# Joint first norm, closing norm among the recurrent projection's tiles, and gate preparation among the gated projection's tiles

## What was changed

Four things are done. (1) The stage of the first norm is gone. The squares of the context, of the latent tokens and of the latent tokens times `g_final` are summed during the last quarter of the first block's last MLP; `diff_project` takes a joint gain and a joint row from these sums, and no longer squares and sums its input among its first tiles. (2) The closing norm of the differential attention, its turn to channels, the clearing of the edges and the scaling of `x` itself are done by `DiffEnd` beside the tiles of `rw_project`, whose first weights are loaded at the start of the attention. (3) The stage of gate preparation is gone: its matmuls, logarithms and sums are done by `BesideGla` beside the tiles of `gla_project`. (4) The convolution of the last two channel groups moves from `ssm_project` to the first two tiles of `gla_project`. Both projections with work beside them use three pairs of PSUM banks in place of four.

```diff
+class FinalSums:
...
+    def context_tile(self, dve, k):
+        x = self.x2[:, k, 0:CTX]
+        if k == 0:
+            dve.tensor_tensor(self.context, x, x, ALU.mult).then_inc(self.totalled, 1)
+            return
+        if k >= 3:
+            dve.wait_ge(self.totalled, k - 1)
+        dve.tensor_tensor(self.spare[k % 2], x, x, ALU.mult).then_inc(self.bent, 1)
+        dve.wait_ge(self.bent, k)
+        dve.wait_ge(self.totalled, k)
+        dve.tensor_tensor(self.context, self.context, self.spare[k % 2], ALU.add).then_inc(self.totalled, 1)
+    def act(self, act, j, added, count):
+        act.wait_ge(added, count)
+        if j >= 3:
+            act.wait_ge(self.gathered, j - 2)
+        plain, scaled = (self.plain, self.scaled) if j == 0 else self.slots[j % 2]
+        x = self.x2[:, j, CTX:]
+        act.activation(plain, x, ACT.Square)
+        act.activation(scaled, x, ACT.Square, scale=self.g_final(j)).then_inc(self.squared, 1)
+    def dve(self, dve, j):
+        if j >= 1:
+            dve.wait_ge(self.squared, j + 1)
+            if j >= 2:
+                dve.wait_ge(self.gathered, j - 1)
+            plain, scaled = self.slots[j % 2]
+            dve.tensor_tensor(self.plain, self.plain, plain, ALU.add)
+            dve.tensor_tensor(self.scaled, self.scaled, scaled, ALU.add).then_inc(self.gathered, 1)
...
+class TwiceNormed(Affine):
...
+    def high_shift(self, act):
+        super().high_shift(act)
+        act.wait_ge(*self.made)
+    def low(self, dve, ks, given=False):
+        if 0 in ks:
+            dve.wait_ge(*self.made)
+        super().low(dve, ks, given)
+    def columns(self, pe):
+        early = self.blocks - self.late
+        ones = self.kit.const("ones")[:, 0:1]
+        sources = [(self.sums.context, early, 0), (self.sums.plain, self.late, early),
+                   (self.sums.scaled, self.late, self.blocks)]
+        for total, blocks, at in sources:
+            for b in range(blocks):
+                mm = pe.matmul(self.kit.ps[:, 7, at + b:at + b + 1], total[:, b * P:(b + 1) * P], ones, start=True, stop=True)
+        mm.then_inc(self.summed, 1)
...
+    def mean(self, dve):
+        early, n = self.blocks - self.late, self.blocks
+        bank = self.kit.ps[:, 7, :]
+        dve.wait_ge(self.summed, 1)
+        dve.tensor_scalar(self.stat[:, 0:early], bank[:, 0:early], 1.0 / D_MODEL, EPS, ALU.mult, ALU.add)
...
-        return [ps[:, t % 4 * 2 + s, 0:w] for s, (_, w) in enumerate(affine.spans(t in latent_only))]
+        return [ps[:, t % room * 2 + s, 0:w] for s, (_, w) in enumerate(affine.spans(t in latent_only))]
...
-                    if t >= 4:
-                        pe.wait_ge(emptied, t - 3)
+                    if t >= room:
+                        pe.wait_ge(emptied, t - room + 1)
...
+                if first:
+                    first(dve)
...
                 sp.dma_start(axial[:, :], axial_dram).then_inc(loaded, 16)
+                following(sp)
...
-        with ph as block:
-            @block.vector
-            def _(dve):
...
-                    dve.tensor_reduce(stats[:, 4 * b:4 * b + 4], squares[:, b, :].rearrange("p (h n) -> p h n", h=4),
-                                      AX, ALU.add).then_inc(reduced, 1)
...
-        to_channels(kit, "diff_y", y_tok, blocks, y, gain=pack2(slice(PACK2_AT["subln"], PACK2_AT["subln"] + 1)),
-                    early=following)
+class DiffEnd:
...
+    def scalar_first(self, act):
+        for b in range(self.BLOCKS):
+            act.activation(self.squares[:, b, :], self.y_tok[:, b, :], ACT.Square).then_inc(self.squared, 1)
+        act.activation(self.kit.stat[:, 63:64], self.kit.const("ones")[:, 0:1], ACT.Sqrt)
+    def vector_first(self, dve):
+        dve.memset(self.edges[0], 0.0)
+        dve.memset(self.edges[1], 0.0)
+        dve.memset(self.edges[2], 0.0).then_inc(self.cleared, 1)
+        for b in range(self.BLOCKS):
+            dve.wait_ge(self.squared, b + 1)
+            dve.tensor_reduce(self.stats[:, 4 * b:4 * b + 4], self.squares[:, b, :].rearrange("p (h n) -> p h n", h=4),
+                              AX, ALU.add).then_inc(self.reduced, 1)
+        dve.wait_ge(self.reduced, self.BLOCKS)
+        dve.tensor_scalar(self.stats, self.stats, 1.0 / P, 1e-5, ALU.mult, ALU.add).then_inc(self.normed, 1)
+        dve.wait_ge(self.cleared, 1)
+    def scalar_free(self, act, tile):
+        pass
+    def scalar(self, act, tile):
+        if tile == 0:
+            act.wait_ge(self.normed, 1)
+            act.activation(self.stats, self.stats, ACT.Sqrt).then_inc(self.rooted, 1)
+        if tile == 1:
+            act.wait_ge(self.widened, 1)
+            act.activation(self.row, self.kit.ps[:, 7, :], ACT.Copy).then_inc(self.copied, 1)
+        if tile in (5, 7, 9):
+            for b in range(tile - 5, tile - 3):
+                act.wait_ge(self.turned, b + 1)
+                act.activation(self.y[:, 0:4, b * P:(b + 1) * P],
+                               self.kit.ps[:, 6 + b % 2, :].rearrange("p (c n) -> p c n", c=4), ACT.Copy,
+                               scale=self.gain).then_inc(self.taken, 1)
+    def vector(self, dve, tile):
+        if tile == 1:
+            dve.wait_ge(self.rooted, 1)
+            dve.reciprocal(self.stats, self.stats).then_inc(self.reduced, 1)
+            dve.wait_ge(self.reduced, self.BLOCKS + 1)
+            dve.tensor_scalar(self.stats, self.stats, 1.0 - LAM_INIT, None, ALU.mult).then_inc(self.reduced, 1)
+        if 2 <= tile < 5:
+            dve.wait_ge(self.reduced, self.BLOCKS + 2)
+            for b in range(2 * tile - 4, 2 * tile - 2):
+                out = self.y_tok[:, b, :].rearrange("p (h n) -> p h n", h=4)
+                dve.tensor_tensor(out, out, along(self.stats[:, 4 * b:4 * b + 4], P), ALU.mult).then_inc(self.scaled, 1)
+        if 6 <= tile < 10:
+            dve.wait_ge(self.copied, 1)
+            for k in range(2 * tile - 12, 2 * tile - 10):
+                x = self.x_lat[:, k, :]
+                dve.scalar_tensor_tensor(out=x, in0=x, scalar=self.g_final(k), in1=self.row,
+                                         op0=ALU.mult, op1=ALU.mult)
+    def tensor(self, pe, tile):
+        if tile == 0:
+            for b in range(SEQ // P):
+                mm = pe.matmul(self.kit.ps[:, 7, b * P:(b + 1) * P], self.factor[:, b:b + 1].broadcast_to([P, P]),
+                               self.kit.const("ident"), start=True, stop=True)
+            mm.then_inc(self.widened, 1)
+        if tile in (5, 7, 9):
+            for b in range(tile - 5, tile - 3):
+                pe.wait_ge(self.scaled, b + 1)
+                if b == 1:
+                    pe.wait_ge(self.copied, 1)
+                if b >= 2:
+                    pe.wait_ge(self.taken, b - 1)
+                for c in range(4):
+                    mm = pe.transpose(self.kit.ps[:, 6 + b % 2, c * P:(c + 1) * P], self.y_tok[:, b, c * P:(c + 1) * P],
+                                      self.kit.const("ident"))
+                mm.then_inc(self.turned, 1)
...
-        if 0 <= c < 8:
...
+        if 0 <= c < self.HERE:
+            self.channel(dve, c, self.tapped, c)
+    def channel(self, dve, c, tapped, nth):
+        at = CTX + 2 if c >= self.HERE else 0
+        out = self.conv[:, c, at:]
...
+    GROUPS = [(1, 0), (1, 1), (1, 2), (0, 0), (0, 1), (0, 2)]
+    ASKED_AT = {2: (0, 1), 4: (2, 3), 6: (4, 5)}
+    BENT_AT = {4: (0, 1, 2), 6: (3, 4, 5)}
+    SWEPT_AT = {6: (0, 1), 7: (2,), 8: (3, 4), 9: (5,)}
...
+        if tile == 2:
             pe.wait_ge(self.stepped, 1)
+            pe.wait_ge(self.up_loaded, 32)
+        for g in self.ASKED_AT.get(tile, ()):
+            d, n = self.GROUPS[g]
+            if g >= 2:
+                pe.wait_ge(self.logits_taken, g - 1)
+            for q in range(2):
+                mm = pe.matmul(self.kit.ps[:, 6 + g % 2, q * 256:(q + 1) * 256], self.raw[self.low, d, q * P:(q + 1) * P],
+                               self.gd[self.low, n * 256:(n + 1) * 256], start=True, stop=True)
+            mm.then_inc(self.logits, 1)
...
+        for g in self.ASKED_AT.get(tile, ()):
+            d, n = self.GROUPS[g]
+            logs = self.logs.segment(d, n)
+            act.wait_ge(self.logits, g + 1)
+            for q in range(2):
+                ins = act.activation(logs[:, q, :], self.kit.ps[:, 6 + g % 2, q * 256:(q + 1) * 256], ACT.Identity,
+                                     bias=self.cols("gk_b", 1, 2 * d + q))
+            ins.then_inc(self.logits_taken, 1)
+        if tile < 4:
+            for c in (2 * tile, 2 * tile + 1):
+                if c >= 2:
+                    act.wait_ge(self.gated, c - 1)
+                if c >= self.convolution.HERE:
+                    act.wait_ge(self.tapped, 5 * (c - self.convolution.HERE) + 5)
+                own = slice(self.start(c), WS)
+                act.activation(self.tmps[c % 2][:, own], self.conv[:, c, own], ACT.Sigmoid).then_inc(self.bent, 1)
+        for g in self.ASKED_AT.get(tile, ()):
```

(193 more changed lines are left out.)

161 lines of the change are left out of this document (62 added, 99 removed).

## What the kernel has to compute

```python
# end of the first block
    x = x + jnp.square(jax.nn.relu(h @ w_up[l])) @ w_down[l]
    return rms_norm(x, g_final)

# the second block, each layer (x from above, ctx beside it)
    p_lat = _ada(x, norm1, sh1_l, sc1_l) @ w_in      # _ada: rmsnorm(x, g) * (1 + scale) + shift
    p_ctx = _ada(ctx, norm1, sh1_c, sc1_c) @ w_in
    # layer 0: diff_attention on the first 1536 columns, recurrence (rwkv7) on the other 1792
    # layer 1: state-space branch on 1568 columns, gated linear attention on the rest

# diff_attention, closing norm
    o = rmsnorm(o, subln, eps=1e-5) * (1.0 - lam_init)

# state-space branch: convolution of 5 taps over 8 groups of 128 channels, then silu
    xbc = jax.nn.silu(_dwconv_centred(xbc, conv_w, conv_b))

# gated linear attention: gate, then summed within chunks of 64 tokens
    return hk(jax.nn.log_sigmoid(gd @ up + b) / D_GATE_TAU)
    cum = jnp.cumsum(gc, axis=1)
```

## The kernel as it stood

| quantity | before |
| --- | --- |
| time, median of 3 runs | 4200.5 us (4199.56 to 4211.67) |
| time of the profiled execution | 4199.96 us |
| span of the profiled execution | 4197.9 us, 69275 instructions |
| granted TensorE clock, mean | 0.961 |
| TensorE matmul busy (PE) | 3823.1 us (91%) |
| TensorE weight load busy (PEld) | 3159.0 us (75%) |
| VectorE busy (DVE) | 2178.1 us (52%) |
| ScalarE busy (ACT) | 1415.2 us (34%) |
| GpSimd busy (POOL) | 37.6 us (1%) |
| HBM read and written | 318.77 MB, 22.81 MB |

### Profiler output for the unedited kernel

How to read it: one execution, slowest core, us unless ns; L and a number is a source line. 1 busy time by engine, 2 the same in 40 slices (tenths; PEclk the granted TensorE clock), 3 DMA queues, 4 the chain that set the end, 5 groups by cost and what they waited for, 6 DMA issues and landing times. The chain is left out here.

```text
span 4197.9 us, 69275 instructions
## 1 busy us (share of the span) xinstructions
PE 3823.1 (91%) x29032; PEld 3159.0 (75%) x29032; DVE 2178.1 (52%) x3642; ACT 1415.2 (34%) x2570; POOL 37.6 (1%) x49
## 2 busy tenths in 40 slices
PE   8999999999999899988888788899999989579998
PEld 6767777777767777767677677688888888468887
DVE  5675644444866544443556555443343365565444
ACT  3334532222335422232433444232122333453233
POOL 0000000000000000001000000000000000000000
PEclk9999999999999999999999999899999999689999
DMA  5342444433333444421011000212111220012222
GB/s 168 96 101 60 149 144 147 170 121 95 98 83 103 133 160 161 147 75 35 1 51 62 4 4 5 81 61 70 61 61 61 61 63 19 1 37 85 91 90 80
DMA packets 313959, 345.86 MB, mean 82 GB/s; under 512 B 23840, under 2 KB 289728, under 8 KB 307136
## 3 DMA queue, kind: packets, MB, share of 16 engines
q1 hardware_dynamic: 313664, 341.61, 25.6%
HBM read 318.77 MB, written 22.81 MB: 81 GB/s over the span
## 5 line engine op out<-in xcount | busy, mean ns | idle before, releaser
L290 DVE TENSOR_TENSOR weights_lo<-weight_ring,weights_hi 128x1024 fp32r<-128x1024 f32 x371 | 454.5, 1225 | 1298.4 <-ACT weights_hi L286 1298.2
L286 ACT ACTIVATE weights_hi<-weight_ring 128x1024 fp32r<-128x1024 f32 x371 | 392.7, 1059 | 1347.5 <-PE banks L337 1260.4
L337 PE MATMUL banks<-mlp_hidden_hi,weights_hi 128*128 128x512 f32 (+1 forms) x1280 | 478.6, 374 | 3.0 <-DVE mlp_hidden_lo L2415 3.0
L337 PE MATMUL banks<-mlp_hidden_lo,weights_hi 128*128 128x512 f32 (+1 forms) x1280 | 476.8, 372 | 0.0
L337 PE MATMUL banks<-mlp_hidden_hi,weights_lo 128*128 128x512 f32 (+1 forms) x1280 | 476.1, 372 | 0.0
L337 PE MATMUL banks<-normed_hi,weights_hi 128*128 128x258 f32 (+2 forms) x1328 | 444.6, 335 | 18.8 <-DVE diff_project_lo L643 9.3
L337 PE MATMUL banks<-mlp_lo,weights_hi 128*128 128x258 f32 (+2 forms) x1024 | 319.3, 312 | 0.0
L337 PE MATMUL banks<-normed_hi,weights_lo 128*128 128x258 f32 (+1 forms) x928 | 315.4, 340 | 2.7 <-issue 2.7
L337 PEld LDWEIGHTS banks<-normed_hi,weights_hi 128*128 128x128 f32 x1328 | 254.9, 192 | 48.6 <-issue 22.0
L337 PEld LDWEIGHTS banks<-mlp_hidden_hi,weights_hi 128*128 128x128 f32 x1280 | 240.5, 188 | 59.8 <-DVE mlp_hidden_lo L2415 7.6
L337 PEld LDWEIGHTS banks<-mlp_hidden_hi,weights_lo 128*128 128x128 f32 x1280 | 240.3, 188 | 46.6
(11 more groups left out here) (601 smaller groups left out, 7839.0 us busy)
## 6 DMA issues: line engine op xcount, KB each, us to landing
weight_ring<-in_w SPq DMA_DIRECT2D x64, 1024.0 KB, 5.3
mod_chunks<-in_mod_w SPq DMA_DIRECT2D x24, 2048.0 KB, 10.4
weight_ring<-in_w_in SPq DMA_DIRECT2D x42, 1024.0 KB, 5.4
weight_ring<-in_w_up SPq DMA_DIRECT2D x32, 1024.0 KB, 5.8
weight_ring<-in_w_down SPq DMA_DIRECT2D x32, 1024.0 KB, 5.0
weight_ring<-in_w_in SPq DMA_DIRECT2D x52, 512.0 KB, 4.2
weight_ring<-in_w_out SPq DMA_DIRECT2D x16, 1024.0 KB, 5.4
gate_logits_dram<-gates_staged SPq DMA_DIRECT2D x48, 256.0 KB, 4.5
```

Of the source, the lines that this page charges most:

```text
L286: act.activation(self.w_hi[:, t % 2], self._raw(t), ACT.Copy).then_inc(self.w_rounded, 1)
L290: dve.tensor_tensor(self.w_lo[:, t % 2], self._raw(t), self.w_hi[:, t % 2].bitcast(F32), ALU.subtract)\
L337: mm = pe.matmul(bank, a[:, k, :], b[:, k, t0:t0 + w], start=(k == 0 and n == 0), stop=(k == KD - 1 and n == 2))
```

## A guess before measuring

TensorE was taken to wait through stages without large matmuls and to be the limit inside projections. Gains of 12 + 11 + 20 + 5 = 48 us from 4200.5 us gave 4152 us, within 4137 to 4172.

## Measured

Faster: a run takes 1.1% less time than it did.

The changed kernel takes 4155.99 us (median of 4 runs, 4151.72 to 4160.51) where the kernel before takes 4200.37 us in the same comparison. The ratio is 0.989 with a 95% interval of 0.9876 to 0.9903, so 44 us less by the medians. The forecast was 4152 us.

What follows compares the result with a forecast made beforehand.

Steps and rivals of the forecast that it cites:

- first norm: Stage before the differential projection, 17.7 us from first square to first weight split; 12 us taken as gained.
- closing norm: End of the differential attention: 17.0 us to the recurrent projection's first weight split, about 15.8 saved; 11 us taken.
- gate preparation: Stage before the gated scan: 28.7 us, near 31 with the load ahead of it; 20 us taken as gained.
- The rule: A stage that disappears pays its length, less its work's cost to TensorE or the neighbouring stages' first and last steps.
- The sum of 48 us: Gains of 12 + 11 + 20 + 5 us, taken from 4200.5 us to give 4152.5 us.
- The risk named there: At the closing norm: weights loaded ahead may delay the attention's table by a microsecond.
- last convolutions: End of the state-space projection: VectorE ends late by two groups, 7.3 us; 5 us taken as gained.
- where about 1 us was forecast: At the first norm: the last squares and sums lengthen the MLP's tail by about 1 us.
- about 5 us of new waits: Gated projection, three bank pairs: waits expected from ScalarE's bursts after tiles 4 and 6 and VectorE's sums at tiles 6 to 9.
- the 5 us forecast: Gate matmuls, now in TensorE's path: 10.6 us at a clock near 0.5, so about 5 us at full clock.
- ScalarE's burst of some 10 us: Gated projection: ScalarE gets bursts of about 10 us after tiles 4 and 6.
- Slower, by all moved work coming back as waits: Moved ScalarE and VectorE work does not fit under the tiles; turns and gate matmuls add some 10 us: 4210 us; chance 0.02.

## Review

### Why the prediction was right in the sum and wrong in two of its terms

The main cause of the measured 44 us is that TensorE no longer stands through three stages without large matmuls. By the traces, the first norm's stage going gives 18 us, the closing norm's 12 us, and the end of the state-space projection 5 us; the gate preparation's stage gives 30 us, of which the gated projection takes 23 us back. That is 42 us. The spans of the two profiled executions differ by 46.2 us: another 3.9 us come from the last MLP, which the change does not touch, and where a tile of the second projection takes 5.44 us instead of 5.60 in every kernel with the new norms; why is open. With the two norms alone the kernel took 4167.0 us against 4203.2 us of the kernel before on the same chip (31 us by the ratio of runs, 24 to 37), with convolutions and gates alone 4190.2 us (12 us, 8 to 16).

- The rule was that a vanished stage pays its length less what its work costs TensorE and the edges. It held for the closing norm and the convolutions; the first norm gave more than the 17.7 us of its stage, and at the gates the costs were mis-sized. The sum of 48 us came within 4 us of 44, and that is in part luck: the gates gave 13 us less than forecast, the first norm 6 us more, and 3.9 us that nobody counted came from the last MLP.
- The closing norm was put at 11 us and gave 12.4. The 24 turns to channels and four small matmuls fit among the tiles of the recurrent projection with one wait of 1.1 us. The risk named there, that loading weights early delays the attention's table, did not come: TensorE waited 6.4 us for the table before and after.
- The last convolutions were put at 5 us and gave 4.9: TensorE's wait ahead of the gated projection fell from 7.7 to 2.8 us.
- The first norm was put at 12 us and gave 18.1. In the traces of the two kernels the first weight split of `diff_project` comes 13.3 us earlier, in a run that was 1.1 us late when the modulation's last matmuls began. It does so although the sums lengthened the tail of the first block's last MLP: the modulation's copies start 2.1 us later against that mark, where about 1 us was forecast. Another 3.6 us are gained inside the projection: the squares and sums over all of its input no longer stand among its first tiles, the column matmuls run ahead of it where TensorE had to wait anyway, and TensorE ran at half clock for about 2.8 us after its first matmul instead of 4.9. I had counted the stage alone; these parts were not taken out one by one.
- The gate preparation was put at 20 us and gave 7. The stage itself is worth the 30 us that were counted. The term that failed is "about 5 us of new waits" in the projection that takes the work; the waits came to 12.1 us, and half-clock time that was not counted at all cost 6.3 us more. The projection lengthened by 24.9 us in the changed kernel's own trace where 10 were counted. Three sets of gate matmuls cost 6.0 us at full clock, three times 1.99 us, near the 5 us forecast. New waits are 9.35 us, 1.82 us and 0.91 us, and two stretches of matmuls at half clock, of about 6.8 and 5.9 us, cost half of their length, 6.3 us. That makes 24.4 of 24.9 us. With only convolutions and gates moved the projection lengthened by 21.0 us; there the first of the two half-clock stretches is missing.
- Where the long wait came from had been seen only in part. I had named ScalarE's burst of some 10 us (8.9 in the trace) and VectorE's sums, and laid them side by side; they stand in series. VectorE did the sums of two groups, 6.7 us, ahead of scaling the gated projection's tile 6; only then could ScalarE store tile 6, do its burst, and round the weights of tile 9. With the sums placed behind the scaling the wait fell from 9.35 to 2.64 us, and the kernel took 4148.1 us, which by the times alone cannot be told from the changed kernel; with ScalarE's last exponentials and logarithms left out the wait fell to 3.52 us. Part of the burst is two table loads of 1.28 us, one for the exponential and one for the logarithm. The Trainium skill, in "ScalarE: Activation LUTs", section "Table sets: the hidden batching unit", names a set that holds both functions, with one load for the two; in this trace a load stands ahead of each.
- The clock inside the gated projection was left out of the forecast. Its fall to 0.50 (1.2 GHz) behind a pause made a short wait dearer: 1.82 us of waiting were followed by 6.8 us at half clock, about 3.4 us more. The Trainium skill, in "TensorE: Matmul & The Clock Gate", section "A second HAM failure mode: psum-queue depth-cycling", tells of a kernel whose brief idling between groups of matmuls makes the clock go back and forth between its levels; the traces here agree in part, with falls behind 1.82 us and, with the gate matmuls moved behind their tile, behind 0.38 us, but with none behind 1.81 us when only convolutions and gates were moved. Which pause brings the clock down is open.
- Slower, by all moved work coming back as waits, did not happen: three of the four moves kept what they gained, and the fourth gave back 23 us of its 30.

### What to carry to other kernels

When work is put among the tiles of a stage that TensorE limits, follow one tile's chain through all engines (scale, store, added work, next weights): additions on two engines add up where one waits for the other, however much room each has by its share. Put the added work behind the step that frees the next engine, not ahead of it, as the sums behind the scaling showed: the gated projection took 7.5 us less. And price a new pause of TensorE with the half-clock stretch that may follow it.

### What was not expected of the hardware

The granted clock fell from 1.00 to 0.50 for 3 to 7 us after pauses as short as 1.82 us and 0.38 us, when matmuls on 16 of the 128 rows ran beside the pause. It did not always: with only convolutions and gates moved, a pause of 1.81 us beside the same matmuls left it at 1.00. With no pause beside them they left it at 1.00 in ten sets out of ten, over five kernels.

In the last MLP a tile of the second projection takes 5.44 us in the five kernels with the new norms and 5.60 us in the two with the old ones, at a granted clock of 1.00, though the change does not touch it. No run here takes this apart.
